# Gated linear attention of blocks 1 to 3 spread by halves over ticks 1 to 20

**Profiler page.** The page is one execution under the profiler, slowest core; times in us unless marked ns, Lnnn a source line. Parts: engine busy times, 40 slices in busy tenths (PEclk is TensorE's granted clock), DMA queues, the critical chain, the costliest instruction groups (busy, mean ns, idle before and its releaser), DMA issues.

```text
span 1640.2 us, 12662 instructions
## 1 busy us (share of the span) xinstructions
PE 1342.4 (82%) x3680; PEld 652.5 (40%) x3680; DVE 1092.9 (67%) x2437; ACT 660.9 (40%) x1692; POOL 596.2 (36%) x529
## 2 busy tenths in 40 slices
PE   8999998768967789897887798988676788788775
PEld 3445554334432344443443343543333333333332
DVE  0324587767787676776767777777877776676654
ACT  0331332367432276643333376643333333333322
POOL 0000442423434434443444344443444443334441
PEclk9999999979988999998989899999889999999999
DMA  8434799979999999999999999999999999999995
GB/s 285 180 115 164 320 413 410 409 265 347 418 409 415 416 417 420 420 415 371 408 418 417 416 417 414 360 416 414 405 417 416 411 413 417 416 421 421 421 413 210
DMA packets 127253, 618.02 MB, mean 377 GB/s; under 512 B 11840, under 2 KB 45648, under 8 KB 61520
## 3 DMA queue, kind: packets, MB, share of 16 engines
q0 software_dynamic: 73728, 536.90, 79.5%
q1 hardware_dynamic: 53456, 80.31, 13.9%
HBM read 615.08 MB, written 2.10 MB: 376 GB/s over the span
## 4 chain that ended last, share of the span: by engine, by line
DMA 41%; PE 40%; ACT 8%; DVE 6%; issue 3%; POOL 2%; SPq 0%; DVEq 0%; POOLq 0%; ACTq 0%
DMA ring<-in_experts_dram,idx 38%; PE bank L812 22%; PE bank L583 4%; DVE ring L1281 3%; PE bank L781 3%; POOL ring L558 2%; DMA wst<-in_w_query_dram 2%; PE bank L580 2%; PE bank L755 2%; ACT small L1041 2%; ACT L1037 1%; PE bank L614 1%; ACT diag L1047 1%; PE bank L660 1%; ACT L930 1%
## 5 line engine op out<-in xcount | busy, mean ns | idle before, releaser
L812 PE MATMUL bank<-ring,diag 128*128 128x512 f32 x1740 | 873.9, 647 | 268.9 <-ACT diag L1047 258.2
L558 POOL DMA_INDIRECT ring<-in_experts_dram,idx x512 | 593.3, 1159 | 1013.9 <-PE bank L812 667.1
L812 PEld LDWEIGHTS bank<-ring,diag 128*128 128x128 f32 x1740 | 342.1, 206 | 721.1 <-ACT diag L1047 357.0
L1281 DVE CUSTOM_DVE_ANT_0 ring<-ring,linear_sb 128x1024 f32<-128x1024 f32 x256 | 311.2, 1222 | 198.8 <-DMA ring<-in_experts_dram,idx 197.6
L1281 DVE CUSTOM_DVE_ANT_0 ring<-ring,x_first 128x1024 f32<-128x1024 f32 x256 | 310.6, 1223 | 163.2 <-DMA ring<-in_experts_dram,idx 162.5
L1037 ACT ACTIVATE small<-small 128x2 f32<-128x2 f32 x256 | 51.9, 203 | 625.9 <-DVE small L1281 625.0
L1047 ACT ACTIVATE diag<-ident,small 128x128 f32<-128x128 f32 x435 | 155.2, 395 | 8.4
L1041 ACT ACTIVATE small<-small 128x1 f32<-128x1 f32 x512 | 122.8, 287 | 8.4
L781 PE MATMUL bank<-wst,x1T 128*128 128x256 f32 x512 | 117.7, 383 | 2.5 <-DMA wst<-in_w_query_dram 2.5
L781 PEld LDWEIGHTS bank<-wst,x1T 128*128 128x128 f32 x512 | 98.1, 192 | 29.1 <-issue 16.6
L1294 DVE SCALAR_TENSOR_TENSOR acc<-ring,small,acc 128x1024 f32<-128x1024 f32 x77 | 98.4, 1278 | 10.0 <-ACT small L1041 6.7
(11 more groups left out here) (170 smaller groups left out, 1021.4 us busy)
## 6 DMA issues: line engine op xcount, KB each, us to landing
wst<-in_w_query_dram SPq DMA_DIRECT2D x32, 1024.0 KB, 25.2
wst<-in_w_out_dram SPq DMA_DIRECT2D x16, 1024.0 KB, 11.4
ring<-in_w_in_dram SPq DMA_DIRECT2D x4, 2048.0 KB, 10.7
ring<-in_experts_dram,idx POOLq DMA_INDIRECT x512, 12.7
wst<-in_w_in_dram SPq DMA_DIRECT2D x6, 1024.0 KB, 17.0
ring<-in_xT_dram SPq DMA_DIRECT2D x4, 512.0 KB, 6.8
wst<-in_w_in_dram SPq DMA_DIRECT2D x4, 512.0 KB, 7.6
wst<-in_w_in_dram SPq DMA_DIRECT2D x1, 2048.0 KB, 9.1
```

The source lines that it names most:

```text
L558: g.indirect_dma_start(rows[s], None, experts, bass.IndirectOffsetOnAxis(ap=idx[:, col:col + 1], axis=0)).then_inc(landed[s], 16)
L812: mm = t.matmul(bank[n][:], diag[:, s, :], rows[s][:, D + n * 512:D + (n + 1) * 512], start=VALS[m] == (VALS[b * SLOTS - 1] if b else 0) + ...
L1281: ins = v.tensor_tensor_reduce(u, u, x_sb[b % 2], 1.0, 0.0, ALU.mult, ALU.add, dots[:, s:s + 1])
```

**Starting point.**

| | before |
|---|---|
| time, median of 3 runs (lowest to highest) | 1636.1 us (1635.11 to 1638.45) |
| the profiled execution's own time, and its span | 1642.2 us, 1640.2 us |
| busy: TensorE matmul, VectorE, ScalarE, GpSimd | 1342.4, 1092.9, 660.9, 596.2 us |
| expert gathers (queue 0) | 512 issues, 536.90 MB, 79.5% of 16 engines' span |
| DMA over the span | 618.02 MB, mean 377 GB/s |
| chain that ended last, by engine | DMA 41%, PE 40%, ACT 8%, DVE 6% |

**Computes.**

```python
def gla_mixer(q, k, v, log_a):        # chunks of 64, four heads, dk 64, dv 128
...
    att = jnp.where(causal, jnp.einsum('nbhcd,nbhjd->nbhcj', q_in, k_in), 0.0)
    o_intra = jnp.einsum('nbhcj,nbhje->nbhce', att, v)

    def step(state, inp):
        qi, ks, vi, dec = inp
        o_inter = jnp.einsum('bhcd,bhde->bhce', qi, state)
        state = state * dec + jnp.einsum('bhjd,bhje->bhde', ks, vi)
        return state, o_inter
...
def hybrid_mixer(x, w_in, w_gla_gate, b_gla_gate, gla_norm_g, sb_norm_g, w_out):
...
    o_gla = rms_norm(o_gla, gla_norm_g).reshape(B, S, GLA_WIDTH).astype(x.dtype) * jax.nn.silu(g_g)
    o_sb = stick_breaking(q_s.reshape(B, S, SB_HEADS, SB_DH), ...)
    o_sb = rms_norm(o_sb, sb_norm_g).reshape(B, S, SB_WIDTH).astype(x.dtype)
    return jnp.concatenate([o_gla, o_sb], axis=-1) @ w_out

def peer_ffn(x, w_query, sub_keys, expert_u, expert_v):
...
        u = expert_u[ib]
        h = jax.nn.gelu(jnp.einsum('tkd,td->tk', u, xb).astype(jnp.float32), approximate=False)
        vsel = expert_v[ib]
        return jnp.einsum('tk,tkd->td', (gb * h).astype(xb.dtype), vsel)
```

**Change tried.** The attention scores and the output of each of blocks 1 to 3 are now made by halves (the even and the odd heads), each half with its own steps, one every three ticks from tick 1. Scores (columns 0 to 255) and output (columns 256 to 511) share bank 7; before, two banks held the two halves, and the output overwrote the scores. The normalised and gated rows are written over the block's gate columns in gg instead of back into og, so og is free after the gate. The transposes of the gated rows are made in ticks 20, 21 and 22, and ScalarE copies each a tick later. Stick-breaking of block 1 begins at tick 20 instead of 26, still spread up to tick 43. In every block the transpose of the stick-breaking rows stands a tick before its copy. The masked scores lie in another buffer of sp_sb, and the waits follow.

```diff
@@ -88,7 +88,7 @@
 TILE1 = {_k: _n + _k[0] for _k, _n in TILE0.items()}
 Z_BANK = [3 + (n + 1) % ZB for n in range(NZ)]
 
-GLA_BANKS = {0: (2, 3), 1: (5, 6), 2: (3, 4), 3: (5, 6)}
+GLA_BANKS = {0: (2, 3), 1: (7, 7), 2: (7, 7), 3: (7, 7)}
 PASS_2_BANK = 3
 HEADS_T_BANK = {"qs": 4, "ks": 5}
 TURN_BANK = {0: 6, 1: 7, 2: 7, 3: 7}
@@ -103,7 +103,7 @@
          "pick", "routed"]
 QUERY_LEAD = 16
 X1T_AT = 45
-PASS_2_AT, LINEAR_AT, STICK_1_AT = 1, 20, 26
+PASS_2_AT, LINEAR_AT, TURN_AT, STICK_1_AT = 1, 1, 20, 20
 
 
 def tile_steps(i):
@@ -137,10 +137,11 @@
     plan += tile("gg", 0)
     plan += [("decay_exp", 0), ("decayed", 0)]
     plan += tile("qs", 0)
-    plan += [("kst", 0), ("copy_kst", 0), ("att", 0), ("mask_att", 0)]
+    plan += [("kst", 0), ("copy_kst", 0)] + [(step, (0, par)) for step in ("att", "mask_att") for par in range(2)]
     ks0 = tile("ks", 0)
     plan += ks0[:2] + [("su", 0), ("state", 0), ("heads_T", "qs"), ("copy_heads_T", "qs")]
-    plan += ks0[2:] + [("gla_out", 0), ("copy_gla", 0), ("squares", (0, 0)), ("roots", (0, 0)), ("gate", (0, 0)),
+    plan += ks0[2:] + [(step, (0, par)) for step in ("gla_out", "copy_gla") for par in range(2)]
+    plan += [("squares", (0, 0)), ("roots", (0, 0)), ("gate", (0, 0)),
                        ("su", 1), ("state", 1)]
     vs0 = tile("vs", 0)
     plan += vs0[:1] + [("heads_T", "ks"), ("copy_heads_T", "ks")] + vs0[1:2]
@@ -190,7 +191,7 @@
 def finish(b, t):
 
     out = [(t, ("copy_sb", b)), (t, ("mix", (b, 0))), (t + 1, ("squares", (b, 1))), (t + 1, ("mix", (b, 1))),
-           (t + 1, ("roots", (b, 1))), (t + 2, ("gate", (b, 1))), (t + 3, ("turn", (b, 1))),
+           (t + 1, ("roots", (b, 1))), (t + 2, ("gate", (b, 1))), (t + 2, ("turn", (b, 1))),
            (t + 3, ("copy_oT", (b, 1))), (t + 4, ("mix", (b, 2))), (t + 5, ("mix", (b, 3))),
            (t + 6, ("residual", b)), (t + 6, ("variance", b)), (t + 6, ("root", b)), (t + 7, ("normalise", b))]
     return out, t + 8
@@ -208,14 +209,17 @@
 
 def linear():
 
-    out, t = [], 0
+    out = []
     for b in range(1, NB):
-        a = LINEAR_AT + 2 * (b - 1)
-        out += [(a, ("att", b)), (a + 1, ("mask_att", b)), (a + 2, ("gla_out", b)), (a + 3, ("copy_gla", b)),
-                (a + 3, ("squares", (b, 0))), (a + 4, ("roots", (b, 0))), (a + 4, ("gate", (b, 0))),
-                (a + 5, ("turn", (b, 0))), (a + 5, ("copy_oT", (b, 0)))]
-        t = a + 5
-    return out, t
+        for par in range(2):
+            a = LINEAR_AT + 6 * (b - 1) + 3 * par
+            out += [(a, ("att", (b, par))), (a + 1, ("mask_att", (b, par))), (a + 1, ("gla_out", (b, par))),
+                    (a + 2, ("copy_gla", (b, par)))]
+        out += [(a + 3, ("squares", (b, 0))), (a + 3, ("roots", (b, 0))), (a + 4, ("gate", (b, 0)))]
+    for b in range(1, NB):
+        a = TURN_AT + b - 1
+        out += [(a, ("turn", (b, 0))), (a + 1, ("copy_oT", (b, 0)))]
+    return out, a + 2
 
 
 def window(b):
@@ -369,7 +373,7 @@
         cum = ln1[:, 0, :].rearrange("p (h t) -> p h t", h=2)
         t2 = ln1[:, 1, :].rearrange("p (h t) -> p h t", h=2)
         ecum = acc[:].rearrange("p (h t) -> p h t", h=2)
-        attm = sp_sb[:, 0:512].rearrange("p (r h t) -> p r h t", r=2, h=2)
+        attm = sp_sb[:, 1536:2048].rearrange("p (r h t) -> p r h t", r=2, h=2)
 
         x_sb = [x_first[:], linear_sb[:, 0:1024]]
         ln2 = linear_sb[:, 1024:3072].rearrange("p (a d) -> p a d", a=2)
@@ -498,13 +502,11 @@
                     sp_eng.wait_ge(mixed, ORD["mix", (0, 1)])
                     sp_eng.wait_ge(u_ready, 2)
                     sp_eng.wait_ge(cumulated, 2)
-                    sp_eng.wait_ge(go_ready, 1)
                     sp_eng.wait_ge(av_ready, 2)
                     for k in range(KC):
                         sp_eng.dma_start(xT_rest[k], xT_v[:, k, P:SEQ]).then_inc(rest_in, 16)
                 elif step == "load_late":
-                    sp_eng.wait_ge(gated, ORD["gate", (NB - 1, 0)])
-                    sp_eng.wait_ge(go_ready, NB)
+                    sp_eng.wait_ge(go_ready, 2 * NB)
                     sp_eng.dma_start(x_sb[1], x_v[1]).then_inc(x_in[1], 16)
                     load_ln(ln2, 2, ln2_in)
                 elif step == "load_x":
@@ -652,7 +654,6 @@
                     pe.wait_ge(heads_copied, 2)
                 else:
                     pe.wait_ge(p2_copied, 3)
-                    pe.wait_ge(gla_copied, NB if n >= 4 else 3)
                     pe.wait_ge(x1T_copied, b)
                     if n >= ZB:
                         pe.wait_ge(w_exp, n - ZB + 1)
@@ -682,7 +683,6 @@
                     if b:
                         pe.wait_ge(sb_copied, b)
                         pe.wait_ge(x1T_copied, 1)
-                        pe.wait_ge(gla_copied, NB)
                 for j in range(4):
                     h = 2 * j + par
                     for c in range(b + 1):
@@ -691,27 +691,24 @@
                                       vs[:, c, h * SD:(h + 1) * SD], start=c == 0, stop=c == b)
                 mm.then_inc(av_ready, 1)
 
-            def att(b):
+            def att(b, par):
                 pe.wait_ge(qk_ready, 1)
                 if b:
-                    pe.wait_ge(x1T_copied, 1)
-                    pe.wait_ge(mix_used, 1)
-                    pe.wait_ge(gla_copied, max(b - 1, 1))
-                    pe.wait_ge(p2_copied, 3)
-                for h in range(GH):
-                    hp, par = h // 2, h % 2
-                    q = par * GDK
+                    pe.wait_ge(st_ready, 7)
+                    pe.wait_ge(gla_copied, ORD["copy_gla", (b, par)] - 1)
+                q = par * GDK
+                for hp in range(2):
                     mm = t.matmul(bank[GLA_BANKS[b][par]][:, hp * P:(hp + 1) * P], kin[q:q + GDK, hp, b * P:(b + 1) * P],
                                   qgT[q:q + GDK, hp, b * P:(b + 1) * P], start=True, stop=True)
                 mm.then_inc(att_ready, 1)
 
-            def gla_out(b):
-                pe.wait_ge(attm_ready, b + 1)
+            def gla_out(b, par):
+                pe.wait_ge(attm_ready, ORD["mask_att", (b, par)])
                 pe.wait_ge(st_ready, 2 * b + 1)
                 pe.wait_ge(ev_done, TILE_AT["vg", b] + 1)
-                for h in range(GH):
-                    hp, par = h // 2, h % 2
-                    q, ob = par * GDK, bank[GLA_BANKS[b][par]]
+                q, ob = par * GDK, bank[GLA_BANKS[b][par]][:, 256:512]
+                for hp in range(2):
+                    h = 2 * hp + par
                     mm = t.matmul(ob[:, hp * GDV:(hp + 1) * GDV], attm[:, par, hp, :], vg[:, b, h * GDV:(h + 1) * GDV],
                                   start=True, stop=False, skip_group_check=True)
                     for r in range(2):
@@ -732,8 +729,8 @@
                 else:
                     pe.wait_ge(oT_copied, ORD["turn", (b, i)] - 1)
                     pe.wait_ge(x1T_copied, 1 if i == 0 else b)
-                    pe.wait_ge(st_ready, 7)
-                o = (og, os_)[i]
+                    pe.wait_ge(gla_copied, 2 * NB)
+                o = os_[:] if i else gg[:, b, :]
                 for k in range(4):
                     mm = t.transpose(bk[:, k * P:(k + 1) * P], o[:, k * P:(k + 1) * P], ident[:])
                 mm.then_inc(turned, 1)
...
@@ -919,13 +916,11 @@
                 if n >= SP_BUFS:
                     b, par, _ = SB_TILES[n - SP_BUFS]
                     act.wait_ge(zc_ready, TILE1[b, par] + 1)
-                if n == 0:
-                    act.wait_ge(go_ready, 1)
                 if n == 2:
                     act.wait_ge(p2_done, KC * 3)
                     act.wait_ge(av_ready, 2)
-                if n == 4:
-                    act.wait_ge(go_ready, NB)
+                if n == 3:
+                    act.wait_ge(go_ready, 2 * NB)
                 buf = sp[n % SP_BUFS]
                 act.preload_act_table_set("natural_log_exp_and_others")
                 st(a.activation(buf, bank[Z_BANK[n]][:], ACT.Abs))
@@ -937,23 +932,21 @@
             def weights(n):
                 act.wait_ge(zc_ready, n + 1)
                 if n == 2:
-                    act.wait_ge(gated, ORD["gate", (NB - 1, 0)])
-                    act.wait_ge(go_ready, NB)
+                    act.wait_ge(turned, ORD["turn", (NB - 1, 0)])
+                    act.wait_ge(go_ready, 2 * NB)
                 if n >= W_BUFS:
                     b, par, _ = SB_TILES[n - W_BUFS]
                     act.wait_ge(av_ready, 2 * b + par + 1)
                 a.activation(wT(n), bank[Z_BANK[n]][:], ACT.Exp).then_inc(w_exp, 1)
 
-            def copy_gla(b):
-                act.wait_ge(go_ready, b + 1)
+            def copy_gla(b, par):
+                act.wait_ge(go_ready, ORD["gla_out", (b, par)])
                 if b:
-                    act.wait_ge(turned, ORD["turn", (b - 1, 0)])
+                    act.wait_ge(gated, ORD["gate", (b - 1, 0)])
                     act.wait_ge(ms_ready, ORD["squares", (0, 1)])
```

(38 more changed lines are left out.)

**Predicted.** The gathers were taken to set the pace, two rows a tick at 5.1 us. From 1636 us, 22 us for the ended turn-taking came off and 5 us of costs were added: 1619 us, range 1612 to 1629.

**Effect.** Run time stayed within half a per cent, down by 0.29%.

The changed kernel took 1633.03 us (median of 13 runs, 1628.12 to 1636.99), the kernel before 1637.61 us on the same chips (13 runs, 1633.72 to 1643.24). The ratio is 0.9971, with a 95% interval of 0.9958 to 0.9984: 4.6 us faster between the medians, where 17 were forecast. The profiled execution of after took 1635.88 us with a span of 1633.9 us.

A forecast was written before the change was run, and what follows sets the result against it.

The forecast's parts named there:

- its 2 to 4 us: Attention moved into ticks where TensorE is 94% busy: matmuls and scores exceed its free time, so 2 to 4 us come back.
- stick-breaking's start at tick 20: Stick-breaking steps six ticks earlier share ticks with the copies; exponentials and table loads crowd ScalarE, costing 2 to 3 us.
- the 22 us to be gained: Ending ScalarE's and TensorE's turn-taking at the transposes removes about 22 us, with one tick of 5 us bridged.
- take turns at the transposes: ScalarE waits 7.29 and 9.75 us for transposes of gated rows, next values wait behind the copy, gathers find no free ring rows.
- The 27.6 us that the forecast started from: Lost from the weights at 324.70 to those at 377.70 us: five ticks took 53.0 us, at full rate 25.4.
- The way to the other side: Pass 2 ends late, ring starves ticks 1 to 20: 29 us lost for 22 gained, 1643 us; slower put at 0.03.

**Why the prediction was wrong.**

It forecast 1619 us (1612 to 1629) and 17 us of gain; the kernel took 1633.03 us, 4.6 us below the one before. The direction was right, the size was not.

The main cause: what moved into ticks 1 to 20 cost far more than its 2 to 4 us, because the roots of the norm went along, into ticks 7, 13 and 19, and had been priced at nothing. With these roots alone left out the kernel took 1624.08 us, ratio 0.9920 (0.9903 to 0.9936) beside the 0.9971 of the change. That is 8.4 of the 12.4 us that the gain fell short. The rest lies in two sizes: stick-breaking's start at tick 20 cost more than forecast (begun at tick 26 the kernel took 1626.3 us, ratio 0.9943, 0.9923 to 0.9963, which is 4.6 us), and the 22 us to be gained were in part read from a profiled execution slower than the median.

The moves were not needed for the gain. With the decoupling alone (gated rows over the gate columns, copies of the transposes a tick later, attention still at ticks 20 to 26) the kernel took 1622.85 us, beside 1636.21 for the one before, ratio 0.9921 (0.9904 to 0.9937). With attention moved as well, and stick-breaking still from tick 26, 3.6 us of these 12.9 are lost again, with the start at tick 20 another 4.6. The intervals of neighbouring kernels overlap, so the 3.6 and the 4.6 are less sure than their sum of 8.2.

Times of ticks are taken in one profiled execution of each kernel, from the Gelu that starts one tick's weights to that of another; in two executions of one plan such a time differed by 4.1 us. An estimate of the time lost in a stage is its length less the time that its DMA bytes need at 420 GB/s. That is the rate of the five ticks 24 to 29 in the kernel with the start at tick 26, whose DMA share was full there; another rate moves all rows alike.

| kernel | ticks 0 to 20: us, MB, us lost | ticks 20 to 45: us, MB, us lost |
|---|---|---|
| before | 125.3, 51.41, 2.9 | 169.3, 61.39, 23.1 |
| after | 138.1, 52.59, 12.9 | 151.4, 60.07, 8.4 |
| after, stick-breaking from tick 26 | 134.0, 52.60, 8.8 | 144.1, 59.96, 1.4 |
| after, no roots | 127.9, 51.33, 5.7 | 148.2, 61.33, 2.2 |
| before, decoupled only | 125.9, 51.66, 2.9 | 149.8, 61.00, 4.6 |

Point by point:

1. ScalarE and TensorE take turns at the transposes, and this goes: right. The waits of 7.29 and 9.75 us are gone, of the three copies only one still waits (3.16 us), and with the decoupling alone ticks 20 to 45 fell from 169.3 to 149.8 us.
2. That the turn-taking's end, with attention out of the way, removes about 22 us: the mechanism right, the size right for the profile and too large for the timed runs. With attention moved and stick-breaking at tick 26 the loss in ticks 20 to 45 fell from 23.1 us to 1.4. But the profiled execution of before took 1642.2 us, 6 us above the 1636.1 that the sum was taken from, so its idle times may hold some us that a median execution lacks. Some 2.5 us of the 6 lie ahead of tick 0, which came at 173.8 us there and at 170.3 to 171.7 us in all nine other traces; where the rest lies is open. The decoupled kernel shows the same: its loss in ticks 0 to 45 fell by 18.5 us in the profiles, and the timed runs gained 12.9. The working was off as well. The 27.6 us that the forecast started from are the 53.0 us of ticks 24 to 29 less five ticks at 5.1 us, and that counts two gathers a tick and nothing else. The DMA queues carried more there in the kernel before (q0 are the gathers; packets, MB, share of 16 engines):

```profile
DMA packets 2489, 15.65 MB, mean 295 GB/s; under 512 B 260, under 2 KB 260, under 8 KB 900
q0 software_dynamic: 1783, 13.00, 63.8%
q1 hardware_dynamic: 704, 2.62, 14.9%
```

At 420 GB/s 15.65 MB take 37.3 us, so 15.7 us were lost in these five ticks by this estimate; the rest of the 23.1 lies in other ticks.
3. That attention in the busy ticks costs 2 to 4 us is the step that failed. It priced TensorE's matmuls and nothing else. The loss in ticks 0 to 20 rose from 2.9 us to 12.9 (8.8 in the kernel with the start at tick 26, whose plan is the same up to there). For the matmuls nothing contradicts the price: with them kept and the masks, copies, squares, roots and gates left out, these ticks took 128.4 us beside 125.3. That the step from the decoupled kernel to the one with attention moved as well cost 3.6 us by ratio, inside 2 to 4, bears nothing out: it is 5.9 us more lost in ticks 0 to 20 and 3.2 us less in ticks 20 to 45.
4. The term that was put at nothing is the roots of each block's norm, moved along into ticks 7, 13 and 19. ScalarE's order is roots, then the weights. So the weights, whose dot products are done, wait for VectorE's squares and then for two table loads. The chain of waits of the kernel after goes through it (start, length, what):

```profile
213.71 1.12 issue
214.91 0.62 DVE os L1158
215.55 0.70 DVE ms L1160
216.47 1.28 ACT L961
217.76 0.21 ACT ms L962
218.22 1.28 ACT L1030
219.75 0.49 ACT small L1034 x2
220.26 0.41 ACT diag L1040
220.72 3.78 PE bank L809 x4
```

The squares (L1158, L1160) start at 214.91 us, as soon as the dots are done, and the weights' Gelu follows the second table load at 219.51 us. TensorE stands idle for 4.87 us and then runs the values in 3.78 us where 1.88 is usual; at the other two roots it waited 0.57 and 4.21 us. The projection matmuls behind the first of them (L616) start at 224.29 us in TensorE's timeline; without the roots they start at 217.44. Without the roots, all else kept, the kernel took 1624.08 us (ratio 0.9920, 0.9903 to 0.9936): 8.4 us below the change by ratio, and ticks 0 to 20 took 127.9 us instead of 138.1. The Trainium skill, "ScalarE activation tables: per-element evaluation and per-set limits", section "What a function is on this engine", says that two functions in different sets are one table load of 1283 ns apart; every table load in these traces took 1283 ns, and the roots between two Gelus pay it twice.
5. That stick-breaking six ticks earlier costs 2 to 3 us: mis-sized, with the roots ahead of it. It measured 4.6 by ratio, and ticks 20 to 45 took 144.1 us with the start at 26 instead of 151.4; begun at tick 23 they took 144.3. With the start at 20, ScalarE was busy 19.41 of 20 us from 320 to 340 us, and from the weights of tick 21 to those of tick 23 it took 6.7 us a tick.
6. The way to the other side, that TensorE's load and VectorE's masks and squares starve the ring in ticks 1 to 20, happened in a weaker form: 12.8 us in the profiles. But its reason was mainly another engine. Without the roots, but with all the matmuls, masks and squares, only 2.6 us of the 12.8 remained.

The parts do not add up, and the table shows why. The roots give 8.4 us and the start at tick 26 gives 4.6, 13.0 together, while the decoupling alone stands 8.2 us below the change. Without the roots ticks 20 to 45 lose only 2.2 us even with the start at tick 20, so the early start seems to cost its 4.6 us only behind the roots, which leave the ring short of gathered rows. No run leaves out both. In the decoupled kernel the roots stand in ticks 24 to 28, two of them beside the first softplus steps, and may cost there too; no run took them out of that kernel.

**What to carry to other kernels.**

A long wait of one engine for another is only a cost if the engine that bounds the stage stands still meanwhile. ScalarE waited 23.2 us for attention's matmuls in ticks 1 to 20 of the changed kernel and still 19.5 us in the kernel without the roots, whose ticks 0 to 20 were 10.2 us shorter; what had gone were TensorE's gaps behind the roots, 9.7 us with them and 1.7 us in the same ticks without. When work is moved into a busy stage, price what goes with it on every engine, in its order within the tick: a step of 0.4 us ahead of the critical one cost up to 4.9 us of TensorE's time with its table loads and the wait for its input. Try the cheap part of a change alone first: here it gained 12.9 us, and the whole 4.7. Price a stage at full rate by all the bytes that the DMA queues moved in it, and compare the profiled execution's own time with the median before its idle time is counted as loss.

**What the hardware showed.**

The idle time behind the first roots cost TensorE twice. After the gap of 4.87 us the four records of the values took 3.78 us in place of 1.88, and the next values took 1.88 again. The granted clock while they ran, and just behind them, reads in the profile of the kernel after:

```profile
220.70:224.50 3.80, 3.79 (x5) 1.72 (x6) 3.70 (x11) 1.08 (x4) 0.45 (x1) 0.50 1.02 412
225.00:229.00 4.00, 4.00 (x14) 2.32 (x13) 3.93 (x8) 0.00 (x0) 2.15 (x2) 1.00 1.03 418
```

That is the lower of two levels, 1.2 GHz, and then the higher, 2.4 GHz. The stretch from 280 to 300 us, in which TensorE waited 3.53 us for a weight piece, had a granted clock of 0.83, that from 240 to 260 us, without a gap, 1.00. Not every gap costs this: after waits of 2.07 and 2.16 us in ticks 21 and 22 the values took 1.98 us. And it is not new with the change, since the kernel before has one such case in ticks 0 to 20, 3.64 us after a wait of 2.46. The Trainium skill, "TensorE: Matmul & The Clock Gate", section "What's actually happening", names two levels, 1.2 GHz for an array that was idle and 2.4 GHz for a busy one; the granted clock of 0.50 and the ratio of 2.0 between 3.78 and 1.88 us agree.
